# Delta-net mixer: diagonal-block solves started earlier, decays on ScalarE and VectorE, one z projection moved between the two duos

**Profiler page.** The page is one execution under the profiler, slowest core; times in us unless marked ns, Lnnn a source line. Parts: engine busy times, 40 slices in busy tenths (PEclk is TensorE's granted clock), DMA queues, the critical chain, the costliest instruction groups (busy, mean ns, idle before and its releaser), DMA issues. The chain is left out here.

```text
span 1878.1 us, 20199 instructions
## 1 busy us (share of the span) xinstructions
PE 1667.1 (89%) x7907; PEld 926.6 (49%) x7907; DVE 617.1 (33%) x1736; ACT 355.5 (19%) x875; POOL 111.2 (6%) x81
## 2 busy tenths in 40 slices
PE   6898589999989898999979999998899769899996
PEld 5787474333337544333337533333688656433332
DVE  0676733111121523111123311112378663311113
ACT  1353121101012422110010210001253312210101
POOL 1021100000000000000000000000011300000000
PEclk8998899999999999999999999999899879999998
DMA  8601159999996338999988699998740225899995
GB/s 214 194 9 35 39 182 353 365 392 398 393 397 220 119 112 300 394 397 393 392 319 312 222 365 393 397 393 283 196 122 12 65 79 203 318 393 396 394 393 196
DMA packets 262651, 504.61 MB, mean 269 GB/s; under 512 B 29689, under 2 KB 82537, under 8 KB 262554
## 3 DMA queue, kind: packets, MB, share of 16 engines
q1 hardware_dynamic: 257338, 484.39, 71.1%
q0 software_dynamic: 5216, 18.88, 2.5%
HBM read 495.86 MB, written 7.38 MB: 268 GB/s over the span
## 5 line engine op out<-in xcount | busy, mean ns | idle before, releaser
L613 PE MATMUL bank<-WGU,SC 128*64 128x512 f32 x1536 | 339.2, 594 | 2.7 <-ACT SC L665 2.7
L613 PEld LDWEIGHTS bank<-WGU,SC 128*64 128x64 f32 x1536 | 107.6, 137 | 210.9 <-issue 207.5
L647 PE MATMUL bank<-WD,SC 128*64 128x512 f32 x640 | 148.7, 597 | 17.3 <-ACT SC L674 12.4
L721 DVE COPY XT<-bank 64x512 f32<-64x512 f32 x128 | 88.1, 688 | 227.7 <-PE bank L647 226.9
L613 PE MATMUL bank<-M,SC 128*64 128x512 f32 x512 | 120.7, 624 | 9.6 <-DMA M<-moe_w_up 9.6
L658 PE MATMUL bank<-XT,SC 128*128 128x512 f32 x256 | 117.9, 604 | 5.9 <-DVE XT L721 5.9
L715 DVE TENSOR_TENSOR SC<-SC,bank 128x256 f32<-128x256 f32 x64 | 26.7, 416 | 280.0 <-ACT SC L670 280.0
L670 ACT ACTIVATE SC<-bank 128x256 f32<-128x256 f32 x64 | 24.5, 383 | 473.5 <-PE bank L613 473.5
L1531 PE MATMUL bank<-XT,WGU 128*128 128x256 f32 x384 | 91.0, 396 | 12.1 <-ACT WGU L1928 12.1
L1531 PE MATMUL bank<-XT,M 128*128 128x256 f32 x384 | 87.2, 386 | 13.5 <-PEq L153 9.9
L647 PE MATMUL bank<-M,SC 128*64 128x512 f32 x384 | 89.7, 598 | 9.3 <-ACT SC L674 9.3
(11 more groups left out here) (246 smaller groups left out, 2067.3 us busy)
## 6 DMA issues: line engine op xcount, KB each, us to landing
WGU<-moe_w_gate SPq DMA_DIRECT2D x96, 1024.0 KB, 14.4
WGU<-moe_w_up SPq DMA_DIRECT2D x96, 1024.0 KB, 14.3
WD<-moe_w_down SPq DMA_DIRECT2D x40, 2048.0 KB, 17.1
M<-moe_w_down SPq DMA_DIRECT2D x24, 2048.0 KB, 19.0
M<-moe_w_gate SPq DMA_DIRECT2D x32, 1024.0 KB, 16.0
M<-moe_w_up SPq DMA_DIRECT2D x32, 1024.0 KB, 15.5
M<-a_w_in SPq DMA_DIRECT2D x24, 512.0 KB, 6.4
WGU<-a_w_in SPq DMA_DIRECT2D x24, 512.0 KB, 6.7
```

The source lines that it names most:

```text
L613: last = k.nc.tensor.matmul(k.bank[6][64 * c:64 * c + 64, :], self.T["XG"][:, kk, 64 * b:64 * b + 64], weights[:, kk, :, 256 * c:256 * c + ...
L647: last = k.nc.tensor.matmul(k.bank[7][64 * c:64 * c + 64, :], self.T["HT"][:, f % 2, f // 2, :], weights[:, f, 512 * c:512 * c + 512], sta ...
L721: last = self.k.nc.vector.tensor_copy(self.T["Y"][64 * b:64 * b + 64, 512 * c:512 * c + 512], self.k.bank[7][64 * c:64 * c + 64, :])
```

**Old kernel.**

| what | value |
|---|---|
| median of 3 runs | 1878.39 us (1870.38 to 1878.83) |
| the profiled execution, and its span | 1880.06 us, 1878.1 us |
| mean granted TensorE clock | 0.957 |
| PE busy | 1667.1 us, 89% |
| VectorE (DVE) busy | 617.1 us, 33% |
| ScalarE (ACT) busy | 355.5 us, 19% |
| GpSimd (POOL) busy | 111.2 us, 6% |
| both delta-net mixers | about 50 to 275 us, and 1350 to 1580 us of the span |

**Task.**

```python
def _chunk_gated_delta(q, k, v, g, beta):          # once forward, once on the flipped sequence
    G = jnp.cumsum(g, axis=-1)
    gamma = jnp.exp(jnp.where(incl, G[..., :, None] - G[..., None, :], -jnp.inf))
    kk = jnp.einsum("bhntd,bhnsd->bhnts", k, k)
    m = jnp.where(strict, kk * gamma, 0.0) * beta[..., :, None]
    tri = m + jnp.eye(c, dtype=F32)
    sol = lax.linalg.triangular_solve(tri, rhs, left_side=True, lower=True, unit_diagonal=True)
    ...
    aqk = jnp.einsum("bhntd,bhnsd->bhnts", q, k) * gamma
    ...                                            # state carried from chunk to chunk

def gated_deltanet_mixer(x, w_in, conv_w, a_log, dt_bias, norm_w, w_out):
    proj = x @ w_in
    qkv = jax.nn.silu(_depthwise_conv_centred(proj[..., :3 * GDN_WIDTH], conv_w))   # 5 taps
    z = proj[..., 3 * GDN_WIDTH:4 * GDN_WIDTH].reshape(b, s, GDN_HEADS, GDN_HEAD_DIM)
    ...
    o = o_fwd + o_bwd
    o = o * lax.rsqrt(jnp.mean(o * o, -1, keepdims=True) + 1e-6) * norm_w.astype(F32) * jax.nn.silu(z.astype(F32))
    return o.reshape(b, s, GDN_WIDTH).astype(x.dtype) @ w_out
```

**Modification.**

- The centre tap of the convolution is a scaled copy on ScalarE; VectorE does the other four.
- `NM`'s decays are formed by a Relu with a bias on ScalarE straight from PSUM. VectorE forms those of `AQ`, after the normalisation. GpSimd forms none. ScalarE scales the values (`VB`), keeps all reduced blocks and both halves of `S`.
- Each pair's systems are written whole to device memory by one DMA and read from it as blocks by two; GpSimd turns blocks with a multiply by a 0/1 mask. `inverse` reads another order in `ET`.
- 36 solve steps of duo 0 are placed before pair 2's `front`, and the counts after it change; those of duo 1 are spread over `phase_c(0)` in another way.
- z of pair 3 is projected in `phase_c(0)` and after it (`last_z`). The norm's gain is applied when the output is turned.

```diff
+            def centre(p, x):
+                f = 2 * p + x
+                wait(act, "pad_ready", 2 * f + 2)
...
+                for part in range(3):
+                    last = nc.scalar.activation(T["CV"][x][:, part, :], T["PAD"][x][:, part, CENTRE:CENTRE + SEQ], ACT.Identity,
+                                                scale=T["taps"][:, (3 * CENTRE + part) * GH + f:(3 * CENTRE + part) * GH + f + 1])
+                last.then_inc(s["centre_ready"].h, 1)
...
-                warm_table(k, ACT.Exp)
+                if p + 1 < PAIRS:
+                    centre(p + 1, 0)
+                wait(act, "grow_done", p + 1)
+                for m in (4, 5, 6, 7, 0, 1, 2, 3):
+                    last = nc.scalar.activation(mm(T["NM"][p], m), mm(k.bank[4 - m // 4], m % 4), ACT.Relu, bias=scalar(7, p, m))
+                    if m % 4 == 3:
+                        last.then_inc(s["decay_raw"].h, 1)
+
+            def values(p):
+                for m in range(SYS):
+                    last = nc.scalar.activation(mm(T["VB"][p], m), mm(k.bank[5], m % 4), ACT.Identity, scale=scalar(2, p, m))
+                last.then_inc(s["vb_ready"].h, 1)
...
             def phase_a(p):
-                wait(act, "decay_raw", p + 1)
-                nc.scalar.activation(T["NM"][p], T["NM"][p], ACT.Exp, scale=-1.0).then_inc(s["decay_ready"].h, 1)
                 for x in range(2):
                     wait(act, "nt_done", 2 * p + x + 1)
                     nc.scalar.copy(T["QK"][p][:, 512 * x:512 * x + 512], k.bank[2 + x][:, :]).then_inc(s["nt_ready"].h, 1)
+                warm_table(k, ACT.Exp)
+                wait(act, "decay_raw", 2 * p + 2)
+                nc.scalar.activation(T["NM"][p], T["NM"][p], ACT.Exp, scale=-1.0).then_inc(s["decay_ready"].h, 1)
+                values(p)
                 wait(act, "q_decay_raw", p + 1)
                 nc.scalar.activation(T["AQ"][p], T["AQ"][p], ACT.Exp).then_inc(s["q_decay_ready"].h, 1)
                 if p + 1 < PAIRS:
                     pads(p + 1, 1)
+                    centre(p + 1, 1)
                     silu(p + 1, 0)
...
             pads(0, 0)
+            centre(0, 0)
             pads(0, 1)
+            centre(0, 1)
...
             write_blocks(0)
+            read_blocks(0)
             write_blocks(1)
-            read_blocks(0)
+            read_blocks(1)
             write_blocks(2)
+            read_blocks(2)
             write_inverse(0)
+            write_blocks(3)
             read_inverse(0)
-            write_blocks(3)
-            read_blocks(1)
+            read_blocks(3)
...
                     while ops:
                         ahead(ops, 2)
                         if p == 2:
-                            ahead(solving, 3)
+                            ahead(solving, 5)
+                    if p == 1:
+                        ahead(solving, 36)
                     front(p + 1)
...
-            z = [piece for p in range(PAIRS) for piece in project_z(p)]
+            z = [piece for p in range(PAIRS - 1) for piece in project_z(p)]
+            last_z = project_z(PAIRS - 1)
...
                 solve_second(d, True, [output(d, False, 0), output(d, False, 1)])
+                if d == 0:
+                    last_z.pop(0)()
...
             phase_c(0)
+            while last_z:
+                last_z.pop(0)()
             phase_c(1)
...
             def phase_c(d):
                 wait(dve, "y_zero", d + 1)
-                keep(d, False, 0)
-                keep_reduced(d, False)
-                ahead(solving, 4)
-                keep(d, False, 1)
-                ahead(solving, 4)
-                keep(d, False, 2)
-                keep_reduced(d, True)
+                for step in range(NB - 1):
+                    keep(d, False, step)
                 decay_first(d, 0)
                 decay_first(d, 1)
                 keep(d, False, 3)
-                ahead(solving, 4)
-                wait(dve, "s_done", 2 * d + 2)
-                nc.vector.tensor_copy(T["S"][:, 512:1024], k.bank[7][:, :]).then_inc(s["s_ready1"].h, 1)
-                ahead(solving, 6)
+                ahead(solving, 12)
                 right_side(d, 0)
                 right_side(d, 1)
-                ahead(solving, 8)
...
+                ahead(solving, 20)
+                for step in range(NB):
+                    keep(d, True, step)
+                    if d > 0 and step == 2:
+                        gated(d - 1)
+                    if step < 2:
+                        scaled_state(d, step)
+                        ahead(solving, 3)
+                    else:
+                        ahead(solving, 6)
+                for pp in range(2):
+                    ahead(solving, 6 + 6 * pp)
+                    add_output(d, pp)
                 ahead(solving, len(solving))
...
-            ahead(solving, 24)
             phase_c(0)
```

More of the change, by code:

```diff
@@ L120, in __init__ @@
         self.BLK = sb("BLK", [P, 1344])
-        self.blocks = [nc.dram_tensor(f"diagonal_{n}", (P, 1024), F32, kind="Internal").ap() for n in ("in", "out")]
+        self.systems = [nc.dram_tensor(f"systems{p}", (8, 16512), F32, kind="Internal").ap() for p in range(4)]
+        self.inverses = nc.dram_tensor("inverses", (P, 1024), F32, kind="Internal").ap()
         self.small = sb("small", [P, 442])
@@ L1330 @@
 NB = P // BLK
-CONV_CHAIN = 3 * (TAPS - 1)
+Z_BANK = [6, 7, 6, 5]
+SYSTEM = NB * (BLK * P + BLK)
+CENTRE = TAPS // 2
+SIDES = [t for t in range(TAPS) if t != CENTRE]
+CONV_CHAIN = 3 * (len(SIDES) - 1)
 SOLVE_STEPS = 4 * (BLK - 2) - 2
@@ L1372, in gdn_tiles @@
     r["ZT"] = [wgu[0][:, 7168:7680], wgu[0][:, 7680:8192], LN[:, 0:512], LN[:, 512:1024]]
-    r["WZ"] = wgu[1].rearrange("p (c n) -> p c n", c=NC)
+    r["WZ"] = [wgu[1][:, 2048 * p:2048 * p + 2048].rearrange("p (c n) -> p c n", c=NC) for p in range(PAIRS)]
     r["Z"] = wgu[1][:, 0:2048].rearrange("p (t n) -> p t n", t=NT)
[L1375 to L1378, removed]
+    r["Y"] = [wgu[0][:, 4096:6144], wd[1][:, 0:2048]]
+    r["VK"] = wgu[1][:, 2048:3072]
+    r["S"] = wgu[1][:, 3072:4096]
+    r["O"] = [wgu[1][:, 4096 + 1024 * d:5120 + 1024 * d] for d in range(DUOS)]
     r["CV"] = [SC[:, 1024 + 768 * x:1792 + 768 * x].rearrange("p (j n) -> p j n", j=3) for x in range(2)]
[L1380 to L1384, removed]
+    r["GS"] = SC[:, 0:256]
+    r["taps"] = SC[:, 256:376]
+    r["ss"] = SC[:, 376:384]
+    r["oss"] = [SC[:, 384 + 4 * p:388 + 4 * p] for p in range(PAIRS)]
+    r["NW"] = SC[:, 400:401]
+    r["steps"] = SC[:, 404:467]
     r["junk"] = SC[:, 1024:2048]
@@ L1588, in write_blocks, with read_blocks @@
                 wait(sp, "nm_ready", 2 * p + 2)
[L1589 to L1600, removed]
+                sp.dma_start(bass.AP(k.systems[p].tensor, 0, [[P, P], [SYSTEM, SYS], [1, P]]), T["NM"][p].rearrange("p (m n) -> p m n", m=SYS)) \
+                  .then_inc(s["blocks_out"].h, 16)
+            def read_blocks(p):
+                wait(sp, "blocks_out", 16 * (p + 1))
+                src = k.systems[p]
+                for r, tile in enumerate((T["LB"], T["BLK"])):
+                    lo = 64 * (p // 2) + 32 * r + 16 * (p % 2)
+                    sp.dma_start(tile[lo:lo + 16, :], bass.AP(src.tensor, 4 * SYSTEM * r, [[SYSTEM // NB, 4 * NB], [P, BLK], [1, BLK]])) \
+                      .then_inc(s["blocks_in"].h, 16)
             def write_inverse(d):
                 wait(sp, "solved", d + 1)
-                sp.dma_start(k.blocks[1][64 * d + 32:64 * d + 64, :], T["LB"][64 * d + 32:64 * d + 64, :]).then_inc(s["inverse_out"].h, 16)
+                sp.dma_start(k.inverses[64 * d + 32:64 * d + 64, :], T["LB"][64 * d + 32:64 * d + 64, :]).then_inc(s["inverse_out"].h, 16)
                 wait(sp, "blocks_turned", 1 + d)
-                sp.dma_start(k.blocks[1][64 * d:64 * d + 32, :], T["BLK"][64 * d:64 * d + 32, :]).then_inc(s["inverse_out"].h, 16)
+                sp.dma_start(k.inverses[64 * d:64 * d + 32, :], T["BLK"][64 * d:64 * d + 32, :]).then_inc(s["inverse_out"].h, 16)
             def read_inverse(d):
@@ L1654, in _ @@
         def _(pool):
[L1655 to L1693, removed]
+            def kept(part, towards):
+                a = T["steps"][part, BLK - 1:BLK]
+                return bass.AP(a.tensor, a.offset, [list(a.ap[0]), [towards, BLK], [-towards, BLK]])
@@ new lines, in turn @@
+            def turn(which, d):
+                if which == "in":
+                    wait(pool, "blocks_in", 64 * (d + 1))
+                else:
+                    wait(pool, "solved", d + 1)
+                part = slice(64 * d + 32, 64 * d + 64) if which == "in" else slice(64 * d, 64 * d + 32)
+                to, source = (T["LB"], T["BLK"]) if which == "in" else (T["BLK"], T["LB"])
+                nc.gpsimd.tensor_tensor(to[part, :].rearrange("p (i j) -> p i j", i=BLK), source[part, :].rearrange("p (i j) -> p j i", i=BLK),
+                                        kept(part, 1 if which == "in" else -1), ALU.mult) \
```

(53 more changed lines are left out.)

117 lines of the change are left out of this document (49 added, 68 removed).

**Forecast.** TensorE paces the first pairs, then the block solves bound the delta-net layers, with VectorE the limit. Net 10.5 us a layer, 21 us over layers 0 and 3: 1878.4 - 21 = 1857 us, 8 times in 10 between 1848 and 1868.

**Outcome.** The edit saved 1.1% of the run time.

| | before | after |
|---|---|---|
| median | 1878.61 us (1870.38 to 1879.83, 6 runs) | 1856.68 us (1851.85 to 1860.71, 6 runs) |
| ratio | | 0.9893, 95% interval 0.9875 to 0.9911 |
| span of the profiled execution | 1878.1 us | 1854.9 us |
| DVE / ACT / POOL busy | 617.1 / 355.5 / 111.2 us | 575.6 / 415.1 / 70.9 us |

What follows compares the result with a forecast made beforehand.

Steps and rivals of the forecast that it cites:

- phase_c(0) starts about 6.5 us earlier: Delta-net layers, before phase_c(0): late z and early solve steps bring inverse 0 about 6.5 us earlier, phase_c(0) at about 176.
- 16 from it and 16 from earlier ones: TensorE's fillers before phase_c(0): 16 of the last filler's 48 instructions and as many earlier leave, one pair's z, 7.0 us.
- Its first part then runs in 18.9 us, as in the second duo: First part of phase_c(0): runs like that of phase_c(1), which took 18.9 us.
- phase_c(1) starts 11 us earlier: Between the duos: solve 1 starts about 190, ends about 218 instead of 229.76, so phase_c(1) starts 11 us earlier.
- That the new order in phase_c helps: Inside phase_c(0): TensorE waits 7.19 us for VectorE, busy with 24 solve steps put ahead of its copies.
- GpSimd's decays no longer disturb VectorE: Solve 0 in the pair loop: VectorE is no longer disturbed by GpSimd's decays; no separate size given.
- The centre taps delay the first pads by 1 us: Before the first pads: ScalarE's centre taps cost 1 us in each layer, counted against the gain.
- The way to a slower kernel: ScalarE's new work holds TensorE some 4 us in three pairs, solve gains half: 1892 us; slower by over 0.5%: 0.04.

**Why the prediction was right in its time and wrong in part of its account.**

The forecast was 1857 us, and the change measured 1856.68 us (before: 1878.61), a ratio of 0.9893 with a 95% interval of 0.9875 to 0.9911, so 20.1 us saved. A match within 0.3 us is luck: single runs lie between 1851.85 and 1860.71 us, and steps of the forecast that missed offset each other. phase_c(d) is TensorE's work on duo d, two of the four pairs of heads; solve d is VectorE's chain of 118 small steps that phase_c(d) waits for; a first part is the first of phase_c's two halves. A time such as 191.8 us is a start in the profiled execution, in layer 0; "earlier" compares starts counted from TensorE's first filler of the mixer; two numbers with a stroke are layers 0 and 3.

- **Main cause of the measured outcome.** The time between the two duos is set by VectorE, which has to finish solve 1 before TensorE can begin phase_c(1). Moving work off and around VectorE shortened that stretch. With only the moves between engines (decays, z's gain, centre taps, values and copies) and the new block transfers in place, and the old schedule, the kernel took 1865.57 us, 14.5 of the 20.1 us by the ratios (0.9923 against before), and phase_c(1) started about 7.4 us earlier in each layer while phase_c(0) started only 1.4 us earlier. The largest single share found: GpSimd no longer multiplies z while that solve begins. With three such multiplies put back on GpSimd, on scratch data, the kernel took 1872.68 us, 7.1 us more, and phase_c(1) started 4.8 us later in each layer; the intervals of the two times just touch. Another 3.0 us a layer is that duo 1's blocks are ready earlier, by the traces of both kernels; no run undoes that part alone. The schedule adds the rest: the early solve steps and the late z (pair 3's z projected after phase_c(0) has begun) together are worth 12.2 us under VectorE's old order in phase_c (0.9858 against 0.9923), and the new order takes 6.6 us of that back. 14.5 + 12.2 - 6.6 = 20.1 us.
- **"phase_c(0) starts about 6.5 us earlier": right.** It started 6.1 and 6.4 us earlier. Solve 0 ended 7.4 us earlier, and GpSimd's masked turn of the inverses took back 1 us (2.92 us, the plain copy before took 1.96). And it takes both parts: with the late z alone it started 0.8 us earlier than before on average, with the early steps alone 2.0 us, with neither 1.4 us, with both 6.3, because the start is the later of the end of the solve chain and the end of TensorE's fillers. All 32 matmuls of pair 3's z left the last filler (10.53 us became 3.62), where the forecast took 16 from it and 16 from earlier ones; the sum, 6.9 us, is as forecast.
- **"Its first part then runs in 18.9 us, as in the second duo": right in size,** 19.2 us in both layers instead of 28.7. But most of that isn't the new order, which has VectorE copy first and solve afterwards: with the old order put back the part takes 20.8 / 20.3 us. What was not seen either is that the late z pays for part of its gain: TensorE waits 4.28 us, the mean granted clock of the next 8 us is 0.66, and this part takes 19.2 us; with z put back before it the clock is 1.00 and the part takes 16.45 us. So z's 4.3 us at the start of phase_c(0) were 1.6 us at the start of phase_c(1). That an idle TensorE falls to its lower clock and works slowly at first after it is stated by the Trainium skill, "TensorE: Matmul & The Clock Gate", "What's actually happening"; the trace agrees, 3.78 us against 1.95 for the same 16 matmuls.
- **"phase_c(1) starts 11 us earlier": mis-sized,** it was 9.4 us, and the mixers are 9.6 us shorter each, where 10.5 were forecast. Solve 1 ended at 220.4 instead of the forecast 218 us: it took 28.6 us as forecast (21 of steps and 8 of copies), but began at 191.8, not 190. (190 + 29 is 219 and 11 less 1 is 10, so the forecast's own terms give 1858 us rather than 1857.) And GpSimd's masked turn of the blocks takes 2.87 us, the plain copy took 1.91: from the end of solve 1 to phase_c(1) it is 8.7 us instead of the 8.0 carried over from before.
- **That the new order in phase_c helps: wrong.** The forecast put TensorE's wait of 7.19 us inside phase_c(0) down to the 24 solve steps ahead of VectorE's copies, counted it among the things that the change removes, and let solve 1 start at about 190. With only the moves in place these 24 steps still stand there, and the wait is 2.69 us, so most of it came with what the moves took away. With the three multiplies on GpSimd put back it is 5.46 us. In the changed kernel solve 1 does start at 191.8, with the blocks ready at 181.5 and VectorE waiting for TensorE in between. With the old order put back, VectorE begins at 181.6, phase_c(0)'s first part takes 1.6 / 1.1 us longer in the two layers, solve 1 ends 3.5 / 4.5 us earlier, and the kernel takes 1851.07 us. A wait of TensorE was the visible cost, and a serial chain on VectorE the real one.
- **"GpSimd's decays no longer disturb VectorE": true of the rows, worth nothing measurable.** With the decays put back on GpSimd in the otherwise changed kernel it took 1859.95 us, ratio 0.9913 (0.9887 to 0.994); in the kernel with the moves only, 1857.26 us against 1865.57. Two solve steps do take 2.62 us instead of 0.46 beside GpSimd, but VectorE got a subtraction of 1.23 us in return, and its two differences moved from a time in which it waits anyway to one in which it doesn't: the steps resume 3.9 us after the reciprocal instead of 1.4.
- **"The centre taps delay the first pads by 1 us": not seen.** TensorE's wait there is 4.83 us, it was 4.93. The taps do stand ahead of the second pads (1.30 us), but ScalarE starts the first ones after 0.83 us of idle time instead of 2.32. The big z load, whose issue took 1.56 us at the end of the stage before, is now issued after that boundary; that this is the reason was not tried.
- **The way to a slower kernel** was that ScalarE's new work would hold up the pads of each pair. Its idle time before them fell from 5.38 to 0.87 us, and TensorE's wait for them stayed at 1.04 us: it did not happen, with 0.87 us to spare.

Left open: the copies of reduced blocks that moved to ScalarE. Put back, they cost nothing that the runs show (0.9913 against 0.9923), though 0.9 us a layer is possible. The scratch multiplies are a stand-in: they run at once after the turn, where the real ones followed a clearing of 1.81 us. The moves of the values and of the centre taps and the new block transfers are in every kernel measured from the change on, so no run gives what each of them is worth.

**What to carry to other kernels.**

When a stretch ends with a serial chain of tiny operations on one engine, ask first when that chain could start and what lies between that and its real start; a wait of the big engine inside the stretch can be worth having, as here 1.6 / 1.1 us of TensorE's time in the two layers bought 3.5 / 4.5 us at the end of the solve. The fastest kernel measured keeps the early steps and the late z and puts the old order back, 1851.07 us. Two changes whose gain is the later of two ends have to be judged together: phase_c(0) started 1.4 us earlier without early solve steps and late z, 2.0 and 0.8 us earlier with either alone, and 6.3 us with both. Before taking work off a disturbing engine, look at what the disturbed one is doing at that time: in the stretch between the duos it was worth about 7 us, in the pair loop nothing.

**What the runs showed of the hardware.**

- A VectorE step with both inputs in SBUF is held for about as long as a two-input GpSimd instruction beside it runs: 1.29, 1.20 and 1.28 us instead of 0.20, 0.20 and 0.32, one for each of three GpSimd multiplies of 1.24 us (3.71 / 3), and 2.34 us for one step beside a GpSimd addition of 2.36 us in the kernel before. The Trainium skill, "SBUF — State Buffer", "Who interferes with whom", says that a VectorE instruction with two SBUF inputs contends with a GpSimd instruction that reads SBUF, since both use one shared read interface; these rows agree.
- VectorE's instructions that take one of their inputs from PSUM were not held here: eight of them took 2.16 us in the changed kernel while GpSimd's masked turn (2.92 us) ran beside them, and 2.15 us elsewhere. Rows of the changed kernel:

```profile
109.57 2.15 DVE L2191 SCALAR_TENSOR_TENSOR M<-M,SC,bank 128x128 f32<-128x128 f32 x8
...
167.95 2.92 POOL L1686 TENSOR_TENSOR BLK<-LN,SC 32x1024 f32<-32x1024 f32 x1 [27.25 <-DVE LN L2145]
...
168.95 2.16 DVE L2191 SCALAR_TENSOR_TENSOR M<-M,SC,bank 128x128 f32<-128x128 f32 x8 [1.15 <-ACT M L1988]
```

- Filling a gap of TensorE ahead of a chain of small matmuls saved time in the chain: with 7.17 us of z in front of phase_c(0), instead of a wait of 4.28 us, it started 4.3 us later, but the granted clock stayed 1.00, the first part took 2.7 us less, and it ended only 1.6 us later.
